# Hybrid decoder step on one core: three stages joined into their neighbours, the start reordered, and the delta rule's second power series turned by VectorE

## The edit

Six things, in the order of the program.

1. **Start.** load_constants is gone as a block. Its loads and its turn stand in project_input, after the first tile's. All four pieces of job 0 are asked for at once (pieces 2 and 3 land in a free buffer), ACT makes their `w_hi`, a first Sqrt on a constant goes ahead of the first tile on ACT, and PE's order is turn(0), the norm weights' turn, turn(1), queries(0), then turn(t), queries(t - 1).
2. **End of project_input.** The last three stores of `projT` are issued by SP instead of POOL.
3. **Gate differences** move from DVE to ACT: one Relu per head of -(row) + G, and the exponential takes scale -1. In the chunk loop two heads each follow an `M` copy of levels 1 and 2.
4. **The inverse.** From chunk 1 on, level 0 makes Y = I - B in one DVE instruction for all heads and X by DVE's own transpose (32 x 32 blocks, which is a whole transpose as long as the inverse is block diagonal in 32s: up to level 4). PE's L1007 goes. At levels 1 to 4 PE makes X's product only and DVE turns X into Y. Outputs and the sample's products are halved and spread over levels, the sample's later steps come a level later, and its addition (`sample_add`) stands behind all levels.
5. **The last pass**: outputs in two halves ahead of the update, then the norm in halves on ACT and DVE, and two stores by SP.
6. **project_output, experts and combine** are one block: no barrier between them, semaphores carry `turns`, `dest`, `weight` and the stored rows.

```diff
@@ project_input, sync / gpsimd @@
+                for u in range(ALLG - LAST, ALLG):
+                    sp.wait_ge(acc_kept, TU + u + 1)
+                    sp.dma_start(d["projT"][u], xr[:, u % XR, :]).then_inc(last_stored, 16)
...
-                    if u >= GC:
+                    if GC <= u < ALLG - LAST:
                         pool.wait_ge(acc_kept, TU + u + 1)
@@ project_input, tensor @@
-                for t in range(NT):
+                turn(0)
+                pe.wait_ge(vec_loaded, 64)
+                nc.tensor.transpose(vec_ps, vec_rows, k.ident[:]).then_inc(vec_turned, 1)
+                turn(1)
+                queries(0)
+                for t in range(2, NT):
                     turn(t)
-                    if t >= 2:
-                        queries(t - 2)
-                queries(NT - 2)
+                    queries(t - 1)
                 queries(NT - 1)
@@ gdn_prompt, tensor @@
+                            if f:
+                                pe.wait_ge(y_turned, turns_before(f) + 2 * (l - 2) + hv + 1) if l > 1 else pe.wait_ge(first_y, f)
-                            for x in range(2):
+                            for x in range(2 if not f or l == LV[f] - 1 else 1):
...
                         if l == 1 and back:
-                            outputs()
-                        if l == 3 and f:
+                            outputs(0, H2)
+                        if l == 2 and f:
+                            sample_products(f - 1, 0, H2)
+                        if l == 4 and f:
                             sample_turn(f - 1)
@@ gdn_prompt, vector @@
+                    if f:
+                        ones2 = eye[:].unsqueeze(1).unsqueeze(1).to_broadcast([P, 2, H2, Q])
+                        dve.wait_ge(b_made, BU[f] + 1)
+                        nc.vector.tensor_tensor(xy[:, f % 2, :, 1], ones2, B[:, 0].rearrange("p (v h) c -> p v h c", v=2), ALU.subtract).then_inc(first_y, 1)
+                        dve.wait_ge(first_y, f)
+                        for hv in range(2):
+                            nc.vector.transpose(xy[:, f % 2, hv, 0], xy[:, f % 2, hv, 1]).then_inc(xy_kept, 1)
...
+                            if f and l < LV[f] - 1:
+                                last = nc.vector.tensor_tensor(mine[:, 0], mine[:, 0], xy_ps[:, hv, 0], ALU.subtract)
...
+                        if f and l < LV[f] - 1:
+                            for hv in range(2):
+                                dve.wait_ge(xy_kept, 2 * (BU[f] + l) + hv + 1)
+                                nc.vector.transpose(xy[:, f % 2, hv, 1], xy[:, f % 2, hv, 0]).then_inc(y_turned, 1)
@@ gdn_prompt, scalar @@
                             nc.scalar.copy(M[0:n, hv, :, 0:w], m_ps[0:n, hv, :, 0:w]).then_inc(m_kept, 1)
+                            if l < 3 and f + 1 < NT:
+                                part = 2 * (2 * l - 2 + hv)
+                                difference(f + 1, part, part + 2)
@@ decoder_step @@
+            output, ffn, last = project_output(k, s), experts(k, s), combine(k, s)
+            with nc.Block() as block:
...
+                @block.tensor
+                def _(pe):
+                    for part in (output, ffn):
+                        part[2](pe)
```

More of the change, by code:

```diff
@@ L196, in project_input @@
     LATE_JOB = (13, 14, 15)
+    LAST = 3
     def column(g):
@@ L219, in pieces_loaded @@
     def pieces_loaded(job, x):
-        return 16 * sum(len(parts(j)) for j in range(job + 1) for y in range(4) if y % 2 == x % 2 and (j < job or y <= x))
+        return 16 * sum(len(parts(j)) for j in range(job + 1) for y in range(4) if y % 2 == x % 2 and (j < job or y <= x) and (j or y < 2))
     with k.scope() as s:
@@ L1281, in _ @@
                             sample_keep_sums()
+                    if back:
+                        sample_add(f - 1)
                     if f + 1 < NT:
@@ L1372, in exp_rows, with difference @@
                     nc.scalar.activation(row_exp[:, :, 0:size(c)], gate_row(c, 0)[:, :, 0:size(c)], ACT.Exp).then_inc(row_made, 1)
+                def difference(c, h0, h1):
+                    n = size(c)
+                    wait_rows(act, c)
+                    if c:
+                        act.wait_ge(attn_made, c)
+                    for h in range(h0, h1):
+                        last = nc.scalar.activation(decay[0:n, h, 0:n], gate_row(c, 0)[0:n, h, 0:n], ACT.Relu, bias=k.G[0:n, c, h:h + 1], scale=-1.0)
+                    if h1 == GH:
+                        last.then_inc(diffed, 1)
                 def exp_decay(c):
@@ new lines, in project_output @@
+    before = s.sb("ro_before", [P, P])
+    iota, lane = s.sb("ro_iota", [P, 64]), s.sb("ro_lane", [P, 1])
+    first, room = s.sb("ro_first", [P, EXPERTS]), s.sb("ro_room", [P, EXPERTS])
+    token = s.sb("ro_token", [P, NT], I32)
+    empty = s.sb("ro_empty", [P, EXPERTS * CAP // P], I32)
+    logits = s.sb("ro_logits", [P, NT, NL])
+    gmax, m1, m2 = (s.sb(f"ro_{n}", [P, NT]) for n in ("gmax", "m1", "m2"))
+    low = s.sb("ro_low", [P, 1])
+    s4, pen = s.sb("ro_s4", [P, GROUPS]), s.sb("ro_pen", [P, GROUPS])
@@ new lines, in on_scalar @@
+    def on_scalar(act):
+        for t, (r0, n) in enumerate(TILES):
+            act.wait_ge(added, t + 1)
+            if t:
+                act.wait_ge(squared, t)
+            nc.scalar.activation(square[0:n, :], x[0:n, t, :], ACT.Square, accum_out=ss[0:n, t:t + 1]).then_inc(squared, 1)
+            act.wait_ge(inverted, t + 1)
+            nc.scalar.activation(rstd[0:n, t:t + 1], inv[0:n, t:t + 1], ACT.Sqrt).then_inc(rooted, 1)
+            act.wait_ge(turn_done, t + 1)
+            if t >= 2:
+                act.wait_ge(routed, t - 1)
+            nc.scalar.copy(hT[:, t % 2, :, 0:n], turned[:, :, 0:n]).then_inc(hT_kept, 1)
+        act.wait_ge(exps_asked, 1)
+        nc.scalar.activation(gd[:], gd[:], ACT.Exp).then_inc(acted, 1)
+        act.wait_ge(weights_asked, 1)
+        nc.scalar.activation(ed[:], dd[:], ACT.Exp).then_inc(acted, 1)
@@ L2592, in experts @@
+    return on_sync, on_gpsimd, on_tensor, on_vector, on_scalar
+def experts(k, s):
     nc, d = k.nc, k.dram
@@ new lines, in experts, with turns @@
+    TURNS = (BLOCKS - 5) // 2
+    def turns(eng, body):
+        eng.wait_ge(k.turns_found, 1)
+        more = eng.value_load(k.turns[0:1, 0:1], min_val=(2 * ROWS // P - 4) // 2, max_val=TURNS)
+        body(0, 0, 2)
+        body(1, 1, 2)
+        with eng.Fori(0, TURNS) as i:
+            with eng.If(i < more):
+                body(i * 2 + 2, 0, 2)
+                body(i * 2 + 3, 1, 2)
+        body(more * 2 + 2, 0, 2)
+        body(more * 2 + 3, 1, 1)
+        body(more * 2 + 4, 0, 0)
+        return more
```

1285 lines of the change are left out of this document (659 added, 626 removed).

## What the kernel has to compute

```python
hn = rms_norm(x, norm_mix)
q_down, kv_down, qkv, z, b_raw, a_raw, gm, gg = jnp.split(hn @ w_in, IN_SPLITS, axis=-1)
...
o_mla = mla_core(q_nope, q_rope, c_kv, k_rope, w_uk, w_uv)
o, conv_state, rec_state = gdn_core(qkv, g, beta, conv_w)
x = x + (sigmoid(gm) * o_mla + sigmoid(gg) * o_gdn) @ w_out
hf = rms_norm(x, norm_ffn)
eid, ew = hier_route(hf, w_group, b_group, w_router, b_router)
x = x + moe_experts(hf, eid, ew, w_gate, w_up, w_down)
```

```python
decay = where(causal, exp(where(causal, G[..., :, None] - G[..., None, :], 0.0)), 0.0)
m = where(strict, einsum('bhik,bhjk->bhij', kb, k) * decay, 0.0) + eye(c)
sol = triangular_solve(m, rhs, left_side=True, lower=True, unit_diagonal=True)
v_new = u - w @ state
out = (q * exp(G)) @ state + attn @ v_new
state = state * exp(g_last) + (k * exp(g_last - G)).T @ v_new
```

## Baseline

| what | value |
|---|---|
| three runs | 2622.63, 2626.85, 2629.61 us |
| the profiled execution | 2630.47 us |
| its span | 2628.8 us |
| mean granted clock of PE | 0.953 |
| busy | PE 92%, DVE 44%, ACT 33%, POOL 25% |

### Profiler output for the unedited kernel

The page is one execution under the profiler, slowest core; times in us unless marked ns, Lnnn a source line. Parts: engine busy times, 40 slices in busy tenths (PEclk is TensorE's granted clock), DMA queues, the critical chain, the costliest instruction groups (busy, mean ns, idle before and its releaser), DMA issues. The chain is left out here.

```text
span 2628.8 us, 48106 instructions
## 1 busy us (share of the span) xinstructions
PE 2416.3 (92%) x19566; PEld 1890.4 (72%) x19566; DVE 1168.1 (44%) x2273; ACT 857.7 (33%) x1783; POOL 658.5 (25%) x705
## 2 busy tenths in 40 slices
PE   6999999999799999699999999899998959999991
PEld 5999999999688888445566666666663537878771
DVE  6376664332257676335555555344442341111115
ACT  5157741141123332214545555244331111111112
POOL 0220000011145556123333330444420121010103
PEclk9999999999779999799999999899998979999996
DMA  4572233334343433220000000676636028999976
GB/s 144 166 242 75 87 104 108 110 127 143 108 127 112 139 107 98 85 74 19 32 25 26 25 26 9 240 274 246 260 145 227 25 89 295 332 333 333 333 268 219
DMA packets 188425, 390.22 MB, mean 148 GB/s; under 512 B 35488, under 2 KB 127044, under 8 KB 171565
## 3 DMA queue, kind: packets, MB, share of 16 engines
q1 hardware_dynamic: 152733, 236.82, 27.4%
q0 software_dynamic: 35504, 150.71, 15.8%
HBM read 306.54 MB, written 89.85 MB: 151 GB/s over the span
## 5 line engine op out<-in xcount | busy, mean ns | idle before, releaser
L136 PE MATMUL pi_acc<-hT_hi,pi_w_hi 128*128 128x352 f32 (+1 forms) x1152 | 377.7, 328 | 0.0
L136 PE MATMUL pi_acc<-hT_lo,pi_w_hi 128*128 128x352 f32 (+1 forms) x1152 | 370.7, 322 | 0.0
L136 PE MATMUL pi_acc<-hT_hi,pi_w_lo 128*128 128x352 f32 (+1 forms) x1152 | 370.7, 322 | 0.0
L136 PEld LDWEIGHTS pi_acc<-hT_hi,pi_w_hi 128*128 128x128 f32 x1152 | 216.6, 188 | 4.0 <-issue 3.8
L136 PEld LDWEIGHTS pi_acc<-hT_lo,pi_w_hi 128*128 128x128 f32 x1152 | 216.5, 188 | 4.0 <-issue 3.8
L136 PEld LDWEIGHTS pi_acc<-hT_hi,pi_w_lo 128*128 128x128 f32 x1152 | 216.4, 188 | 0.0
L1657 PE MATMUL at_sc<-at_keyT,at_qT 96*128 96x512 f32 (+5 forms) x480 | 161.1, 443 | 3.2 <-POOL at_qT L1587 2.3
L1913 ACT ACTIVATE at_p<-at_sc,at_nm 16x16 f32<-16x16 f32 (+5 forms) x144 | 100.7, 699 | 155.3 <-DVE at_nm L1776 154.3
L1774 DVE TENSOR_REDUCE at_mx<-at_sc 16x1 f32<-16x16 f32 (+5 forms) x144 | 101.3, 703 | 96.2 <-PE at_sc L1661 95.0
L2704 PEld LDWEIGHTS ex_gu<-ex_xT,wg 128*128 128x128 f32 x1056 | 128.4, 199 | 19.8 <-issue 19.8
L2429 PE MATMUL po_acc<-po_w,po_mix 128*128 128x512 f32 (+1 forms) x288 | 128.8, 602 | 10.0 <-DMA po_w<-w_out 10.0
(11 more groups left out here) (498 smaller groups left out, 4629.9 us busy)
## 6 DMA issues: line engine op xcount, KB each, us to landing
wg<-w_gate SPq DMA_DIRECT2D x33, 1024.0 KB, 6.9
wu<-w_up SPq DMA_DIRECT2D x33, 1024.0 KB, 9.4
wd<-w_down SPq DMA_DIRECT2D x33, 1024.0 KB, 8.3
pi_piece<-w_in SPq DMA_DIRECT2D x64, 384.0 KB, 3.4
expert_out<-pi_zero POOLq DMA_DIRECT2D x33, 512.0 KB, 11.8
expert_out<-ex_y SPq DMA_DIRECT2D x33, 512.0 KB, 8.9
projT<-pi_xr POOLq DMA_DIRECT2D x24, 524.0 KB, 3.2
convT<-pi_yn POOLq DMA_DIRECT2D x24, 512.0 KB, 2.9
```

The lines of the kernel that those rows point to most:

```text
L136: last = nc.tensor.matmul(out, lhs[a], rhs[b], start=(start and i == 0), stop=(stop and i == 2))
```

## Measured

Change in run time: -1.7%.

| | before | changed |
|---|---|---|
| median | 2628.16 us (4 runs) | 2584.29 us (4 runs) |
| ratio to before | | 0.9828, 95% interval 0.9801 to 0.9855 |
| profiled execution | 2630.47 us | 2585.99 us |
| its span, mean granted clock | 2628.8 us, 0.953 | 2584.3 us, 0.951 |

What follows compares the result with a forecast made beforehand. PE's work and waits were taken as the bound. Terms of -9.8, -6, -2 (recurrence prologue), -26, -5.5 and -4.4 sum to -53.7 us: 2576.8 profiled, less 3.6 gives 2573 us, range 2557 to 2595.

Steps and rivals of the forecast that it cites:

- What bounds the kernel: Whole kernel: time is gained only by taking instructions off PE in dense stretches or shortening stretches where PE waits.
- Start: Start of project_input: early weight loads, ACT's `w_hi` and PE's new order gain 9.8 us, bounds 7 and 12.
- End of project_input: Border to the recurrence: last store on SP lets the next stage start earlier, -6 us, bounds -5 and -7.
- The chunk loop: Recurrence: PE loses 4.8 us per chunk, period 42.2 to 39.0 us; -26 us, bounds -12 and -38.
- What is given back: Chunk loop: waits that the removed PE work had covered return some 1.6 us of the 4.8 per chunk.
- a rival of 5%: Recurrence: PE's granted clock stays low, at 0.62, costing 13 us in each of seven chunks; 2684 us, chance 5%.
- my own sign: Chunk loop: the forecast counts as wrong if the chunk period lies outside 38 to 40 us.
- DVE holds the rings: Chunk loop: level 0's DVE instruction waits for POOL or transposes are slow; period 40.7, -12 us, 2587 us; chance 22%.
- the case that I had priced, POOL first: Chunk loop, level 0: DVE's instruction waits for POOL's `kg`, making the first product 1.1 us late in every chunk.
- Last pass: Recurrence's last pass: update behind the outputs, work overlapped by halves, POOL's product on DVE; -5.5 us, bounds -3.5 and -6.5.
- Joined stages: No barriers from project_output to combine: 2.9 us ahead of experts and 1.5 us ahead of combine, -4.4 us together.
- The forecast of -53.7 us: Whole kernel: the sum of all terms, taking the profiled execution from 2630.47 to 2576.8 us.

Runs made afterwards that it cites:

- experiment 1: The changed kernel with PE making both products at levels 1 to 4 again, DVE subtracting both, no transposes behind the levels; 2606.01 us, ratio 0.9916.
- experiment 6: Also called `dve_order`: changed kernel, DVE's keep_out and sample_own before the transposes, scale's first instruction at level 3, sample_add before level 5's subtractions; 2566.85 us, ratio 0.9787.
- experiment 9: The changed kernel with the last three stores of projT issued by POOL again and no wait for `last_stored`; 2589.54 us, ratio 0.9843.
- experiment 2: The changed kernel with the gate differences of chunks 1 to 8 back on DVE, ACT without the Relus; 2602.47 us, ratio 0.9911.
- experiment 4: The changed kernel with DVE's keep_out (level 3) and sample_own (level 4) ahead of their level's two transposes; 2587.72 us, ratio 0.9831.
- experiment 12: The changed kernel with the state's update ahead of the outputs again in the last pass, the halves kept; 2579.16 us, ratio 0.9806.
- experiment 8: The changed kernel with project_output, experts and combine in three blocks with a barrier between; 2583.88 us, ratio 0.9844.

## Review

### Why the prediction was right, and where it was off

**What bounds the kernel: right.** PE's work, and the stretches without it. Adding 4.1 us of PE work to a chunk added 3.0 us to its period (experiment 1), and with PE's waits shortened the same work took 37.35 us (experiment 6).

**Start: right in size, wrong in its reasons.** -9.5 us against -9.8. The second tile's product starts at 24.34, where I had put 24.4. Against the one execution of the kernel before, the other kernels with this start gained up to 11.5 us, so that the last tenths are luck. Of the shares, the loads at once made 1.6 us or less, and PE's order 3.3 us or more; the rest, such as ACT's `w_hi`, the joined constants and the Sqrt ahead, was not separated.

**End of project_input: right in size.** -6.4 against -6. The sum "the store on SP, then 4.7 us" measured 4.0. My reason, the stores on POOL, is 3.5 us of it (experiment 9); the cause of the rest is open.

**The chunk loop: the term that was off, -19.8 for -26.** PE's loss of 4.8 us measured 4.9. What is given back was put at 1.6 us, though the gaps that I listed add up to 3.0 (1.03 for the sums, 1.25 for the update, 0.7 for the tail) and the shorter rings were named against them without a price. It measured 2.0: 0.65 for the sums (a wait of 1.07 us for an expected 1.45), 1.00 for the update, 0.8 for the tail from the last product to the next chunk, less two waits of 0.25 and 0.21 us in the rings that are gone. So the period of 39.24 us at full clock, for 39.0, came near by luck as to its sum. The transposes took 0.42 us alone for 0.4.

Against the forecast the loop then lacks 0.24 us in each of seven chunks, 1.7 us; the first, slow chunk gave 2.1 us instead of 4; and chunks below full clock cost 4.2 us, four of the six at 0.96 with 0.7 to 0.9 us each and the last, at 0.93, with 0.8. From this 1.1 us goes off, mostly because one chunk was at 0.96 before as well, which I had counted at 42.2. The clock is what I did not count: I had treated it as one bad case (a rival of 5%) and not as a cost that a new pause can bring with it. By my own sign, a period outside 38 to 40, three of the seven were outside (40.18, 40.15 and 40.02). The rival itself, low clock through the whole recurrence, did not happen in the changed kernel; in experiment 2, where pauses were larger, no chunk was at full clock, at 0.85 to 0.92. Its sum of 2684 us also takes off 34 us for the rest, which by the forecast's own terms is 27.7 (2690 us).

**Rival "DVE holds the rings": not at the place named.** L1322 took 0.68 us and did not wait. It started 0.25 us ahead of POOL's `kg`, which took 2.66 us for 2.36 instead; the case that I had priced, POOL first, did not come up. The contention was at the end of level 4, at `scale`: its second instruction, both operands in SBUF, took 2.30 us on average for 0.69 before, and the pair 5.66 us in experiment 4. The Trainium skill (GPSIMD Engine Reference, Specifications) names the condition, DVE instructions with two SBUF inputs beside GpSimd, and these rows agree with it. How much it costs depends on what lies beside it: an estimate from the rows of the result is the rest of the other engine's instruction, from either side.

**Last pass: -3.5 for -5.5.** Halves and order gave 4.1 us from the copy of the new values on, and the stretch ahead of the copy took 0.6 us back, 10.12 us at a clock of 0.50 against 9.49 at 0.68. The update's order was sized at 2.0 us and gave 1.1: the update still stands ahead of the sums, and the outputs took over its place at the lower clock (experiment 12).

**Joined stages: -1.9 ahead of experts, -1.3 to -1.8 by experiment 8, for -2.9.** The first turn came 7.1 us after the gather's issue, not 6. The 1.5 us ahead of combine can't be told from the 3.6 us by which experts differ from one execution to another.

**The forecast of -53.7 us** was thus too large by 6 in the loop, 2 in the last pass, 1 ahead of experts, and by some 1.5 in a dense stretch that took 614.51 or 616.03 us in different executions of the same code. Experts' 3.3 us for 1.5, which may be chance, hid part of it. That the whole lies within the range owes little to this luck: without it the time would be some 2 us higher.

### What to carry to other kernels

When work is taken off the busiest engine, list the pauses that it had covered, and price each twice: as the pause, and as what PE's granted clock loses behind it. Here 0.7 to 0.9 us came on top of 2 us of pauses in four chunks of six, and moving four DVE operations was worth 17 us, beside the 20 us that the change itself had won in the loop. Put an operation with two SBUF inputs where POOL is idle; `scale` took 1.9, 3.5 or 5.7 us by what POOL did beside it. And for parts of a few us compare stretches between fixed marks in several executions, since one of them can move by 1.5 us (project_input) or 3.6 us (experts) by itself.

### What was not expected of the hardware

- PE's clock fell to 1.2 GHz for about 3 us behind two pauses of 1.0 us each, 5 us apart, in four of six chunks, and in four of six again in each of the five other executions of the same loop; with the pauses filled it fell in two of six, and in `dve_order`, where they are 0.4 us and less, in one.
- A VectorE instruction with both inputs in SBUF can be held beside GpSimd: 0.69 us alone, 2.30 us on average in the changed kernel. GpSimd is held as well, 2.82 us for 1.90. A VectorE row with one input in PSUM (L1346, 0.41 us) was not.
- VectorE's transposes of 128 x 256 float32 follow one another every 0.34 us, 0.42 us each, and beside GpSimd (L1325, 923.50, while `kg` ran) a pair took 0.77 us for 0.76.
